# Attention stage of a two-layer transformer kernel: row scores over 128 contraction rows, the row maximum as a row of the second key product, and another order of the head groups' openings

**Trace summary.** The page is one execution under the profiler, slowest core; times in us unless marked ns, Lnnn a source line. Parts: engine busy times, 40 slices in busy tenths (PEclk is TensorE's granted clock), DMA queues, the critical chain, the costliest instruction groups (busy, mean ns, idle before and its releaser), DMA issues. The chain is left out here.

```text
span 1935.8 us, 34342 instructions
## 1 busy us (share of the span) xinstructions
PE 1712.3 (88%) x13214; PEld 1358.0 (70%) x13230; DVE 826.9 (43%) x1479; ACT 617.7 (32%) x1104; POOL 598.7 (31%) x448
## 2 busy tenths in 40 slices
PE   5999968898989778999999948998969799999996
PEld 4578855565656566888887836886647478888785
DVE  2745256554454254643432253002755364443223
ACT  3522122222221244433331153223433443333122
POOL 3124201010100333655553232332022374555230
PEclk8999968898989899999999977998869799999998
DMA  9422047111112320332342201223312033234311
GB/s 224 133 65 73 15 120 235 45 45 44 43 44 65 100 66 22 113 105 87 105 121 76 59 26 50 85 77 99 118 45 65 24 100 107 87 98 125 87 34 47
DMA packets 223074, 158.48 MB, mean 82 GB/s; under 512 B 12539, under 2 KB 216988, under 8 KB 222644
## 3 DMA queue, kind: packets, MB, share of 16 engines
q1 hardware_dynamic: 221118, 151.42, 26.9%
q0 software_dynamic: 1856, 5.70, 1.3%
HBM read 146.39 MB, written 19.02 MB: 85 GB/s over the span
## 5 line engine op out<-in xcount | busy, mean ns | idle before, releaser
L278 POOL TENSOR_TENSOR wlo<-wst,whi 128x1024 bf16<-128x1024 f32 (+1 forms) x180 | 425.6, 2369 | 535.1 <-ACT whi L267 534.9
L294 PE MATMUL ps<-hhi,whi 128*128 128x272 f16 x1664 | 467.2, 281 | 12.6 <-PEq L180 7.6
L295 PE MATMUL ps<-hlo,whi 128*128 128x272 bf16 x1664 | 467.0, 281 | 0.0
L296 PE MATMUL ps<-hhi,wlo 128*128 128x272 f16 x1664 | 466.9, 281 | 0.0
L267 ACT CAST whi<-wst 128x1024 f16<-128x1024 f32 (+1 forms) x180 | 196.7, 1102 | 205.0 <-PE ps L296 194.0
L294 PE MATMUL ps<-whi,hhi 128*128 128x256 f16 (+1 forms) x720 | 198.0, 275 | 5.4 <-PEq L180 5.4
L294 PE MATMUL ps<-g_hi,whi 128*128 128x272 f16 x704 | 198.0, 281 | 0.0
L295 PE MATMUL ps<-g_lo,whi 128*128 128x272 bf16 x704 | 198.0, 281 | 0.0
L296 PE MATMUL ps<-g_hi,wlo 128*128 128x272 f16 x704 | 197.9, 281 | 0.0
L295 PE MATMUL ps<-wlo,hhi 128*128 128x256 bf16 (+1 forms) x720 | 197.6, 274 | 0.0
L296 PE MATMUL ps<-whi,hlo 128*128 128x256 f16 (+1 forms) x720 | 197.6, 274 | 0.0
(11 more groups left out here) (376 smaller groups left out, 2792.6 us busy)
## 6 DMA issues: line engine op xcount, KB each, us to landing
wst<-in_ffn_w_up SPq DMA_DIRECT2D x88, 512.0 KB, 3.8
wst<-in_ffn_w_down SPq DMA_DIRECT2D x32, 704.0 KB, 4.5
wst<-in_gla_w_in SPq DMA_DIRECT2D x24, 512.0 KB, 3.9
wst<-in_nsa_w_in SPq DMA_DIRECT2D x20, 512.0 KB, 3.7
out_win_s<-in_state_win_kv SPq DMA_DIRECT2D x8, 1016.0 KB, 17.1
chunks<-in_cache_nsa_kv SPq DMA_DIRECT2D x16, 256.0 KB, 25.3
chunks<-in_cache_nsa_kv POOLq DMA_DIRECT2D x16, 256.0 KB, 21.3
wst<-in_cache_nsa_kv SPq DMA_DIRECT2D x32, 128.0 KB, 2.4
```

Of the source, the lines that this page charges most:

```text
L278: pool.tensor_tensor(core.wlo[:, k, 0:w], core.wst[:, k, 0:w], core.whi[:, k, 0:w], ALU.subtract).then_inc(core.w_lo, 1)
L294: pe.matmul(out, a_hi, b_hi, start=start and j == 0, stop=False)
L295: pe.matmul(out, a_hi, b_lo, start=False, stop=False)
L296: last = pe.matmul(out, a_lo, b_hi, start=False, stop=stop and j == n - 1)
```

**Timings so far.**

- time, median of 3 runs: 1940.88 us (1938.4 to 1941.13)
- time of the profiled execution: 1937.47 us
- its span: 1935.8 us
- busy: PE, PEld, DVE, ACT, POOL: 1712.3, 1358.0, 826.9, 617.7, 598.7 us
- attention stage: 284.7 to about 657.8 us of the span
- groups 0 to 3, first query transpose to the next group's: 287.4, 371.1, 463.6, 555.6, 646.9 us

**Task.**

```python
o = gates[..., 0:1] * o_c + gates[..., 1:2] * o_s + gates[..., 2:3] * o_w
```

**Modification.**

- Row scores: one matmul over all 128 partitions and all columns up to the tile (query head times key head plus key rest), then the mask. Two matmuls where there were three, none over 64 partitions.
- The row maximum: DVE writes it as bf16 into one column of a 128 x 128 tile `mx` for each query tile (column 64 for y = 0, 96 for y = 1; the rest is zero). PE multiplies these by the negative identity (`turn_shifts`, 4 matmuls of 128 columns for each head), ACT copies the result's partitions 64 to 127 into `ql` (`move_shifts`), and `keys2`, a copy of the key heads by POOL, has a row of ones in partition 64 or 96. The second key product (keys2 times `ql`) so adds the negative maximum, and the product with ones and the 128 DVE multiplications of line 1259 are gone. `ql` now holds the query's rest once; the compressed scores use `kc2`, with zeros below.
- `turn_shifts(g, hh + 1)` stands behind the attend of head hh; `move_shifts` stands on ACT before the sample copies (even hh) or between the sample exponentials and the sample copy (odd hh). Row scores wait at i = 0, y = 0 for the previous `move_shifts`, since it reads bank 4.
- Openings: the queries of heads 0 and 1 are transposed before the wait for banks 2 and 3; the compressed scores wait head by head; the row scores no longer wait for `out_lo`; `turn_out` goes to banks 2 and 3 and behind the row scores; DVE's `rests_of_out` goes behind the row maxima; ACT's copies of `turn_out` go behind its exponentials of the compressed scores and `move_shifts`. The compressed probabilities get buffers of their own.
- DVE's two copies of the sample probabilities (1593, 1594) stand before its four coefficient steps (1583 to 1589).
- `sample_score` and `sample_attend`: the loop over y is the inner one.
- DVE sets up the tables at the stage's start with five more or larger memsets, and PE's first instruction waits for all of them.

```diff
@@ row_scores
-                        pe.matmul(out[:, i * P:w], core.identb[:, :], trin, start=True, stop=False)
-                        last = pe.matmul(out[:, i * P:w], qh[0:DH, hh, i * P:w], kk[0:DH, y, g, i * P:w],
-                                         start=False, stop=True)
-                        if i:
-                            last = pe.matmul(out[:, 0:i * P], qh[0:DH, hh, i * P:w], kk[0:DH, y, g, 0:i * P],
-                                             start=True, stop=True)
-                        last.then_inc(scored, 1)
+                        if i == 0 and y == 0:
+                            pe.wait_ge(shift_moved, since(n))
+                        pe.matmul(out[:, 0:w], qh[:, hh, i * P:w], kk[:, y, g, 0:w], start=True, stop=False)
+                        pe.matmul(out[:, i * P:w], core.identb[:, :], trin, start=False, stop=True).then_inc(scored, 1)
+
+                def turn_shifts(g, hh):
+                    n = 4 * g + hh
+                    pe.wait_ge(maxed, 8 * n + 8)
+                    for i in range(4):
+                        last = pe.matmul(ps[:, MAXB[0], i * P:(i + 1) * P], mx[:, hh % 2, i, :], nident[:, :],
+                                         start=True, stop=True)
+                    last.then_inc(shift_turned, 1)
@@ key_scores
-                        pe.wait_ge(shifts_ready, 8 * n + 8)
+                        pe.wait_ge(shift_moved, n + 1)
+                        if hh == 0:
+                            pe.wait_ge(keys2_set, g + 1)
...
-                        pe.matmul(out, onesb[:, :], shift[:, hh % 2, y, j * P:SEQ], start=True, stop=False)
-                        pe.matmul(out, keys, qh[:, hh, j * P:SEQ], start=False, stop=False)
-                        pe.matmul(out, keys, ql[:, hh, j * P:SEQ], start=False, stop=False)
+                        pe.matmul(out, keys, qh[:, hh, j * P:SEQ], start=True, stop=False)
+                        pe.matmul(out, keys2[:, y, j * P:(j + 1) * P], ql[:, hh, j * P:SEQ], start=False, stop=False)
@@ body of PE
-                    for hh in range(4):
+                    def turn_q(hh):
...
+                    turn_q(0)
+                    turn_q(1)
+                    pe.wait_ge(s.moved_act, since(2 * g))
+                    pe.wait_ge(s.moved_dve, since(4 * g))
+                    turn_q(2)
+                    turn_q(3)
...
-                    pe.wait_ge(out_lo, since(2 * g))
                     for i in range(4):
                         row_scores(g, 0, i)
+                    if not first(g):
+                        turn_out(g)
+                    turn_shifts(g, 0)
                     key_scores(g, 0, 0)
...
                         last.then_inc(attended, 1)
+                        if hh < 3:
+                            turn_shifts(g, hh + 1)
@@ ACT
+                def move_shifts(hh, n):
+                    act.wait_ge(shift_turned, n + 1)
+                    act.copy(ql[DH:P, hh, :], ps[DH:P, MAXB[0], :]).then_inc(shift_moved, 1)
@@ DVE
-                dve.memset(onesb[:, :], 1.0).then_inc(tables_set, 1)
+                dve.memset(mx[:, :, :, :], 0.0).then_inc(tables_set, 1)
+                dve.memset(keys2[DH:P, :, :], 0.0).then_inc(tables_set, 1)
+                dve.memset(kc2[DH:P, :], 0.0).then_inc(tables_set, 1)
...
+                dve.memset(ql[DH:P, :, :], 0.0).then_inc(tables_set, 1)
+                dve.wait_ge(tables_set, 2)
+                for y in range(2):
+                    dve.memset(keys2[DH + 32 * y:DH + 32 * y + 1, y, :], 1.0).then_inc(tables_set, 1)
+                dve.wait_ge(tables_set, 8)
@@ shifts of DVE
-                            dve.tensor_reduce(mx[:, hh % 2, y, i:i + 1], ps[:, MAXB[y], 0:w], AX.X, ALU.max
-                                              ).then_inc(maxed, 1)
-                        for y in range(2):
-                            dve.wait_ge(maxed, 8 * n + 2 * i + y + 1)
-                            dve.tensor_scalar(shift[:, hh % 2, y, i * P:w], nident[:, :], mx[:, hh % 2, y, i:i + 1],
-                                              None, ALU.mult).then_inc(shifts_ready, 1)
+                            dve.tensor_reduce(mx[:, hh % 2, i, DH + 32 * y:DH + 32 * y + 1], ps[:, MAXB[y], 0:w], AX.X,
+                                              ALU.max).then_inc(maxed, 1)
@@ POOL
+                    pool.wait_ge(keys_scored, since(16 * g))
+                    pool.tensor_copy(keys2[0:DH, :, :], kk[0:DH, :, g, :]).then_inc(keys2_set, 1)
@@ sample_score (sample_attend in the same way)
-    for y in range(2):
-        rows = slice(y * 64, y * 64 + 64)
-        for h in range(2):
-            for u in range(2):
-                pe.matmul(ps[rows, h, 0:HALF], s.qst[:, u, :], s.kT[:, y, u, h * HALF:(h + 1) * HALF],
+    for h in range(2):
+        for u in range(2):
+            for y in range(2):
+                pe.matmul(ps[y * 64:y * 64 + 64, h, 0:HALF], s.qst[:, u, :], s.kT[:, y, u, h * HALF:(h + 1) * HALF],
```

More of the change, by code:

```diff
@@ L1049, in banks_back @@
                             pe.wait_ge(s.kT_act, 2 * b + 2)
+                    elif hh == 0 and j == 1:
+                        pe.wait_ge(out_lo, since(2 * g))
                     elif hh and j == 1:
@@ L1073, in body @@
                     pe.wait_ge(exp_done, since(16 * g))
-                    pe.wait_ge(s.moved_act, since(2 * g))
-                    pe.wait_ge(s.moved_dve, since(4 * g))
-                    for hh in range(4):
+                    def turn_q(hh):
                         for i in range(4):
@@ L1080, in body @@
                         last.then_inc(qT_turned, 1)
-                    if not first(g):
-                        turn_out(g)
+                    turn_q(0)
[4 more added lines that the diff above has]
+                    turn_q(3)
                     pe.wait_ge(parts_taken, since(4 * g))
@@ L1089, in body @@
                                  core.ident[0:DH, 0:DH]).then_inc(vc_turned, 1)
-                    pe.wait_ge(kc_lo, g + 1)
-                    pe.wait_ge(q_hi, 4 * g + 4)
-                    pe.wait_ge(q_lo, 4 * g + 4)
+                    pe.wait_ge(kc_lo, 2 * g + 2)
                     for u in range(U):
-                        for q in (qh, ql):
+                        if u % 4 == 0:
+                            pe.wait_ge(q_hi, 4 * g + u // 4 + 1)
+                            pe.wait_ge(q_lo, 4 * g + u // 4 + 1)
+                        for q, kc in ((qh, kcc), (ql, kc2)):
                             last = pe.matmul(ps[:, OUTB, u * 32:u * 32 + 32], q[:, u // 4, (u % 4) * P:(u % 4 + 1) * P],
-                                             kcc[:, :], start=False, stop=(u == U - 1 and q is ql))
+                                             kc[:, :], start=False, stop=(u == U - 1 and q is ql))
                     last.then_inc(cmp_scored, 1)
-                    pe.wait_ge(out_lo, since(2 * g))
                     for i in range(4):
                         row_scores(g, 0, i)
+                    if not first(g):
+                        turn_out(g)
+                    turn_shifts(g, 0)
                     key_scores(g, 0, 0)
@@ L1164, in heads_of_out @@
                         act.wait_ge(out_turned, 2 * g + a - 1)
-                        act.copy(core.hhi[:, 2 * g + a - 2, 0:SEQ], ps[:, MAXB[a], :]).then_inc(out_hi, 1)
+                        act.copy(core.hhi[:, 2 * g + a - 2, 0:SEQ], ps[:, 2 + a, :]).then_inc(out_hi, 1)
+                def move_shifts(hh, n):
+                    act.wait_ge(shift_turned, n + 1)
+                    act.copy(ql[DH:P, hh, :], ps[DH:P, MAXB[0], :]).then_inc(shift_moved, 1)
                 def body(g):
@@ L1173, in body @@
                         act.copy(qh[:, hh, :], ps[:, hh, :]).then_inc(q_hi, 1)
+                    act.wait_ge(cmp_step, 5 * g + 3)
+                    act.activation(pc[:, :, :], pc[:, :, :], ACT.Exp, scale=SCALE).then_inc(exp_cmp, 1)
+                    move_shifts(0, 4 * g)
                     if not first(g):
                         heads_of_out(g)
-                    act.wait_ge(cmp_step, 5 * g + 3)
-                    act.activation(pc[:, :, :], pc[:, :, :], ACT.Exp, scale=SCALE).then_inc(exp_cmp, 1)
                     def expo(hh, j):
@@ L1282, in body @@
                         shifts(0, i)
+                    if not first(g):
+                        rests_of_out(g)
                     dve.wait_ge(exp_cmp, g + 1)
@@ L1492, in sample_attend @@
     pe.wait_ge(s.v_landed, 16 * 5 * (b + 1))
+    both = (slice(0, 64), slice(64, P))
+    for n in range(NPAGE):
+        for y in range(2):
+            pe.matmul(ps[both[y], 0, 0:KVW], s.pT[:, n, both[y]], s.vn[:, y, n, :], start=(n == 0), stop=False)
     for y in range(2):
-        rows = slice(y * 64, y * 64 + 64)
-        for n in range(NPAGE):
-            pe.matmul(ps[rows, 0, 0:KVW], s.pT[:, n, rows], s.vn[:, y, n, :], start=(n == 0), stop=False)
```

(12 more changed lines are left out.)

41 lines of the change are left out of this document (24 added, 17 removed).

**Predicted.** PE's list bounds the inside of a group, the chain PE to DVE and back the openings. Group 0 -5.2, groups 1 to 3 -12.2 each, end -4.8: -46.6 us from 1937.5, plus 3.4, gives 1894; range 1878 to 1914.

**Effect.** Run time went down by 2.9%.

The changed kernel takes 1881.93 us (median of 4 runs, 1881.36 to 1882.67); the kernel before, run beside it, 1939.64 us (4 runs, 1934.58 to 1941.13). The ratio is 0.9707 (95% interval 0.9688 to 0.9726). Forecast were 1894.0 us and a range of 1878 to 1914: right in sign, inside the range, 12 us too high.

A forecast was written before the change was run, and what follows sets the result against it.

The forecast's parts named there:

- Sample pieces: Sample score and attend: both halves run side by side, saving 0.9 and 2.35 us, 8 of each.
- The step between row counts: Row scores: switching between 64- and 128-row matmuls costs time; all at 128 rows saves 0.42 us a tile, 1.68 a head.
- Heads 1 and 2: Key and row scores inside a group: head 1 gains 2.2 us, head 2 1.5, with PE partly waiting for DVE's maxima.
- Head 3: Last head of a group, without row scores: key scores fall from 3.7 to 2.6 us, ACT's exponentials hold banks; gain 0.5.
- Openings: Start of each group: three later ones gain 1.5 us each (ends 0.5 and 4); group 0 gains 1.3 before memsets.
- Memsets: Stage start: DVE's table setup takes 5.2 us where 0.76 was, +4.45; lower end +2.
- Stage end: End of attention stage: wait of 2.67 us becomes about 1.0, last attend falls to about 3.0; together -4.8 us.
- Cover behind attends: Added turn_shifts and ACT copy, 1.1 us after an attend, cost nothing three times in four; uncovered, 13 us.
- (1): Sample score and attend: two halves of one bank do not overlap, 26 us lost, 1920; chance 0.12.
- (4): Row scores: the step between 64 and 128 rows is not what costs 0.1 us; 1904; chance 0.04.
- (2): Head after an odd one: PE's idle lowers the clock, some 7 us in each of four groups, 1908; chance 0.08.
- (3): Full-clock stretches inside groups: PE's waits bring half clock; 200 us of it makes the kernel slower, 1994; chance 0.03.

The follow-up runs named there:

- the pair of three-matmul runs: Changed kernel with row scores in three matmuls a tile again: over 128 rows 1880.60 us, over 64 rows 1898.79 us.
- the two runs that remove it: Changed kernel with DVE's rests_of_out behind the normalisation of the compressed probabilities: 1870.28 us; the same with three large memsets on POOL: 1870.76 us.

**Why the prediction was right, and where its terms were off.**

**Bound.** Right in the main. Inside a group PE's list decided for most of it (of 1.09 us put back in a head, 0.95, 0.23 and 0.65 show), in an opening the chain through DVE; later stages kept their time. The step between 64 and 128 rows and the halves side by side were each shown by runs that do and undo it alone; the columns by a stand-in, the doubled key product. Of the new order of the openings only the place of the sample copies was undone; what the other moves give by themselves is not shown.

**Sample pieces.** 0.9 and 2.35 us were forecast; 0.97 and 2.43 came, in every group. The records of the two halves start side by side in one bank, 16 in 1.95 us where 8 took 1.94. The page "TensorEngine Tiling (Array Packing)" of the Trainium skill, "Gotcha 1: PSUM Pressure", says that different row tiles cannot use one bank at the same time; these are column tiles, and for them the trace shows no such limit. Row tiles in one bank were not tried here.

**The step between row counts.** Right: i = 0 takes 0.22 us where 0.21 was worked out, and the pair of three-matmul runs gives 15.2 us for it.

**Heads 1 and 2.** Head 1 came out as worked out: its scores take 4.7 to 4.8 us (forecast 4.7), PE's own columns and about 0.6 of waiting for the maxima. One number in the working was wrong without harm. "0.03 apart: 4.2 us a head" adds a gap to whole durations, while successive maxima start about 0.08 us before the one ahead ends, so that eight back to back would need 3.3 us (an estimate from the rows above); the row of before shown above already said so. But they don't run back to back: PE and DVE wait for one another at each tile. Head 2 gained 1.85 us by its scores where 1.5 was forecast: they end 6.6 to 7.0 us after the attend rather than 6.8 to 7.3. DVE comes to the maxima 3.4 to 3.9 us after the attend (3.5 to 4.0) and needs 2.7 to 2.8 for tiles 0 to 2 (2.7), and PE ends 0.43 us later. Together with the sample pieces that is 0.2 us over the forecast in the four heads 1 and 1.7 in heads 2.

**Head 3.** 0.9 plus 0.5 were forecast and 1.6 came. Its key scores end 6.1 to 6.2 us after the attend instead of 6.7 to 6.8, that is 0.65 less; the term was 0.15 short. The lengths given with it (3.7 us, falling to 2.6 by columns) were not met: they take 4.3 and 3.66 us, for in both kernels ACT's exponentials hold the banks.

**Openings: the term that was mis-sized.** Their times of arrival were met: first maxima at 10.2 us (forecast 10.5), line 1121 at 20.7 to 20.8 (20.5 to 21.6), 2.5 to 2.7 us of idle ahead of it (3). What was too small is "then 0.4 from shorter rows" for the stretch behind line 1121: at full clock it is 1.35 us shorter, before the sample attend's own gain. It holds three of the four steps of head 0's key scores, of which the product with ones is gone, and of head 1's row scores, which no longer change the row count. Three times 0.95 is the 2.9 us by which the openings were off. The half clock took back what was forecast ("up to 1.5" each) only on average, and that is luck: the same work behind line 1121 takes 8.7, 7.5 and 5.9 us in groups 1 to 3, so that it cost 2.8, 1.6 and nothing. The clock was low for 6.8 us around line 1121 in group 1 and for 3.4 in group 2, and with it the openings gain 3.2, 4.8 and 6.4 us, against 3.85 forecast. Why three equal openings differ isn't settled. The idle time ahead of line 1121 has to do with it, for in the two runs that remove it (six openings) there is no second fall; but it doesn't decide alone, for with the same 2.69 us of it group 3 had none.

**Memsets.** +4.45 was forecast by elements, and +3.7 came. Zeros of two bytes are issued as uint32, at half the elements (0.48 us for 1024). This is what "VectorE: DVE Perf Modes" of the Trainium skill, "Zero memsets can be issued as uint32 (trn2)", says, and the trace agrees; by it the sum would have been +2.7, which is short by 1.0; 0.7 of that are gaps of 0.06 to 0.27 us between these instructions on DVE. The two rows of ones are issued as f16 and cost 0.48 each.

**Stage end.** -4.8 forecast, -4.2 measured, and this hides two errors. The wait became 0.99 as worked out, and the sample attend, with its records at full clock (1.95 us for 16), takes 2.7 us where 6.5 stood: together -5.4. But 1.25 us come back behind it. The coefficient steps now end after the attend, and the last of them has a record of 2.06 us where it had 0.77:

```profile
597.42 1.95 PE L1526 MATMUL ps<-wlo,whi 128*64 128x256 f32 x16 [0.99 <-DVE whi L1621]
...
598.76 2.06 DVE L1629 TENSOR_SCALAR s_group_coef<-const,s_coef 128x4 f32<-128x4 f32 x1
```

It makes the last two matmuls of the piece 0.7 us later; a record of POOL (line 278) runs beside it from 598.67 to 600.80, but no run tests whether that is the reason. The other 0.6 lie between ACT's last copy and the next stage's first matmul.

**Cover behind attends.** `turn_shifts` and ACT's copy at nothing inside a group: for the copy shown by the run that doubles it. In an opening the doubled copy moves line 1121 by 0.15 to 0.5 us.

**The 12 us.** The terms missed 6.8 us in the stage. 2.1 more are of stages that the change doesn't touch. The rest is the 3.4 us that the forecast added because the profile of before lay that far under its median; that of after lies on its median.

**Rivals.** (1) fell with the two runs on the halves, (4) with the pair of three-matmul runs. (2) and (3) fell by the clock: between the first and the last attend of a group it is full in all four groups, before and after; the stage's time at half clock went from 76.0 to 66.9 us instead of growing. (That of the whole run went from 292.9 to 253.1, but it is 277.0 in the run with three matmuls of 128 rows, whose stage is as long; so that number says little.)

**What to carry to other kernels.**

Two products that write different output partitions and would follow one another are worth interleaving record by record: a loop's order alone gave half of this gain. A matmul of 64 rows between ones of 128 can be dearer than its columns; fill it up to 128 rows with zeros if the zeros can be set once. Before costing an engine as the next bound, take the time from the start of one instruction to the start of the next out of a row that holds several, not the mean duration plus a gap, and see whether the two engines rather wait for each other in turn: then added work can be nearly free. When a step is moved ahead of something PE idles for, ask who needs it first: here the low parts, which nobody was waiting for, stood ahead of the normalisation and cost 10.6 us of the stage, some 8 by the idle time and the rest with the clock. And compare stretches at the same clock: one kernel's three equal openings differed by 2.9 us, more than several of the edits tested here.

**What the hardware showed beyond that.**

- Two halves in different output partitions of one bank run with no loss: 16 records of 256 columns in 1.95 us, 8 in 1.94.
- A matmul of 128 columns starts 0.055 us after one of the same row count (0.06 at 64 rows) and 0.15 to 0.16 after one of the other, in either direction.
- Successive reductions of DVE out of PSUM overlap by about 0.08 us: 0.48 us for two of 0.28, 0.76 for two of 0.43.
- The clock can fall twice in one opening: it is at half for 10.2 us, and in two of three openings again for 6.8 or 3.4 us beside an idle of 2.5 to 2.7 us. The same 44 matmuls then take 8.7 or 7.5 us instead of 5.9.
- A memset of 512 f16 ones costs DVE 0.48 us on one partition, as 512 words do on 128.
